# Sliding-window layer: projection and attention in one block, with two heads' scores among the query tiles

**Trace summary.** How to read it: one execution, slowest core, us unless ns; L and a number is a source line. 1 busy time by engine, 2 the same in 40 slices (tenths; PEclk the granted TensorE clock), 3 DMA queues, 4 the chain that set the end, 5 groups by cost and what they waited for, 6 DMA issues and landing times. The chain is left out here.

```text
span 1059.5 us, 15028 instructions; the slowest of 8 cores (1029.5 to 1059.5 us)
## 1 busy us (share of the span) xinstructions
PE 958.5 (90%) x6103; PEld 812.7 (77%) x6103; DVE 512.9 (48%) x1006; ACT 326.9 (31%) x623; POOL 275.0 (26%) x188
## 2 busy tenths in 40 slices
PE   5799995999999999999696999999998768899996
PEld 2566884786586576676596999999996747899995
DVE  1299656468867877640445444443223561322201
ACT  1223511263313323334434445544320041211101
POOL 0093670045332001110155444445440000000000
PEclk9899998799999999989888888888888886788898
DMA  8712116222112112222155244444452602566674
GB/s 192 221 47 64 55 45 194 86 61 65 56 47 74 41 39 84 86 73 90 48 185 199 78 161 160 160 135 162 151 192 71 208 1 101 183 242 243 225 247 138
DMA packets 38013, 129.99 MB, mean 123 GB/s; under 512 B 7408, under 2 KB 17684, under 8 KB 30552
## 3 DMA queue, kind: packets, MB, share of 16 engines
q1 hardware_dynamic: 32056, 111.20, 32.3%
q0 software_dynamic: 5888, 17.83, 5.6%
HBM read 127.35 MB, written 1.09 MB: 121 GB/s over the span
## 5 line engine op out<-in xcount | busy, mean ns | idle before, releaser
L904 PE MATMUL ps_bank<-sb_queries,sb_s_powers 97*128 97x260 f32 (+5 forms) x512 | 139.9, 391 | 7.5 <-ACT sb_s_powers L1048 3.8
L179 POOL TENSOR_TENSOR sb_trunk_weights_lo<-sb_stream_raw,sb_trunk_weights_hi 128x1024 fp32r<-128x1024 f32 (+2 forms) x46 | 113.7, 2472 | 113.6 <-ACT sb_trunk_weights_hi L172 113.6
L904 PEld LDWEIGHTS ps_bank<-sb_queries,sb_s_powers 97*128 97x128 f32 (+1 forms) x512 | 90.1, 193 | 39.1 <-issue 15.8
L188 PE MATMUL ps_bank<-sb_trunk_h_hi,sb_trunk_weights_lo 128*128 128x262 f32 x352 | 109.0, 310 | 7.1 <-POOL sb_trunk_h_lo L1485 7.1
L189 PE MATMUL ps_bank<-sb_trunk_h_hi,sb_trunk_weights_hi 128*128 128x262 f32 x352 | 107.9, 307 | 0.0
L190 PE MATMUL ps_bank<-sb_trunk_h_lo,sb_trunk_weights_hi 128*128 128x262 f32 x352 | 107.8, 306 | 0.0
L172 ACT CAST sb_trunk_weights_hi<-sb_stream_raw 128x2048 fp32r<-128x2048 f32 (+2 forms) x46 | 75.5, 1644 | 104.4 <-PE ps_bank L190 97.3
L179 DVE TENSOR_TENSOR sb_trunk_weights_lo<-sb_stream_raw,sb_trunk_weights_hi 128x1024 fp32r<-128x1024 f32 (+2 forms) x46 | 50.5, 1099 | 115.0 <-ACT sb_trunk_weights_hi L172 115.0
L331 POOL DMA_INDIRECT sb_stream_raw<-cache_T,sb_page_rows x64 | 73.0, 1141 | 103.8 <-PE ps_bank L832 63.6
L1525 PE MATMUL ps_bank<-sb_trunk_h,sb_stream_raw 128*128 128x132 f32 x704 | 96.7, 311 | 3.1 <-DVE sb_trunk_h L1614 3.1
L1525 PEld LDWEIGHTS ps_bank<-sb_trunk_h,sb_stream_raw 128*128 128x128 f32 x704 | 96.5, 224 | 3.3 <-issue 3.3
(11 more groups left out here) (376 smaller groups left out, 1788.3 us busy)
## 6 DMA issues: line engine op xcount, KB each, us to landing
sb_stream_raw<-f_w_gu SPq DMA_DIRECT2D x44, 1024.0 KB, 5.8
sb_stream_raw<-f_w_down SPq DMA_DIRECT2D x32, 704.0 KB, 4.6
sb_stream_raw<-e_w_out SPq DMA_DIRECT2D x8, 768.0 KB, 5.1
sb_stream_raw<-o_w_in SPq DMA_DIRECT2D x6, 1024.0 KB, 5.0
sb_stream_raw<-o_w_out SPq DMA_DIRECT2D x4, 1024.0 KB, 5.2
sb_e_w_in<-e_w_in SPq DMA_DIRECT2D x2, 1536.0 KB, 15.2
sb_e_w_in<-e_w_in SPq DMA_DIRECT2D x8, 256.0 KB, 6.7
sb_x_chunk<-x SPq DMA_DIRECT2D x2, 1024.0 KB, 11.1
```

The lines of the kernel that those rows point to most:

```text
L179: where.tensor_tensor(self.lo[:, n % self.RING, cols], self.stream.raw[:, n % SLOTS, cols], self.hi[:, n % self.RING, cols].bitcast(F32), ...
L188: self.nc.tensor.matmul(out, lo, x_hi, start=start, stop=False)
L904: mm = MM(out[:, c0:LT], kaug[0:rows, hh, kb * P:(kb + 1) * P], qaug[0:rows, h, c0:LT], start=True, stop=kb < 5)
```

**Starting point.**

| What | Value |
|---|---|
| Time, median of 3 runs | 1064.69 us (1058.52 to 1066.33) |
| Time of the profiled execution | 1061.27 us |
| Its span on the slowest core (core 3) | 1059.5 us |
| Spans of the eight cores | 1029.5 to 1059.5 us |
| TensorE matmul busy | 958.5 us (90%) |
| TensorE weight load busy | 812.7 us (77%) |
| VectorE busy | 512.9 us (48%) |
| ScalarE busy | 326.9 us (31%) |
| GpSimd busy | 275.0 us (26%) |

**Computes.**

```python
z = h @ o_w_in[li]                    # 1024 -> 1536 columns: 16 query, 4 key, 4 value heads of 64
q = partial_rope(q, pos)
k = partial_rope(k, pos)
s = jnp.einsum('nbqkgd,nbskd->nbkgqs', qb, kk).astype(f32) * SWA_SCALE
s = jnp.where(mask[None, :, None, None], s, NEG)      # a band of 128 keys back
p = sink_softmax(s, sink)             # a learned logit per head joins the denominator
o = jnp.einsum('nbkgqs,nbskd->nbqkgd', p, vv)
x = x + o.reshape(n, t, SWA_HEADS * SWA_HD) @ o_w_out[li]
```

**Modification.** The two blocks become one. The twelve tiles go through PSUM banks 4 and 5 alone, with semaphores of their own, and ScalarE copies them out instead of VectorE. The value tiles are turned after tile 6; the scores of units 0 and 1 are issued after tiles 7 and 9. The few tokens' steps are spread among the units, and their probabilities and outputs use banks 0 and 1. Three semaphores elsewhere in the program are merged into others. The load of the first three output weights stands behind the stores of keys and values in SyncE's queue.

```diff
-            t_z = tiles.take("D" * 12)
+            units = [(p, half) for p in range(2) for half in range(2)]
+            par_rows = (slice(0, HD), slice(HD, P))
+            m_of = [(q + 8) % 12 for q in range(12)]
+            turned_count = [sum(m_of[r] < 10 for r in range(q + 1)) for q in range(12)]
-                stream.free[s_in1 + q] = [(tiles.full, t_z + 2 * q + 2)]
+                stream.free[s_in1 + q] = [(z_full, 2 * q + 2)]
...
-                    stream.load(sp, s_in1 + SLOTS, s_out1 + SLOTS)
-                    sp.wait_ge(z_ready, 1)
+                    stream.load(sp, s_in1 + SLOTS, s_in1 + 6)
+                    sp.wait_ge(turned_in, 2)
+                    sp.wait_ge(z_out, 4)
                     store(sp, O["kT"].rearrange("c p t -> p c t"), z_k[:, :, HALO:SAMPLE + 1])
                     store(sp, O["vT"].rearrange("c p t -> p c t"), z_v[:, :, HALO:SAMPLE + 1])
+                    stream.load(sp, s_out1, s_out1 + SLOTS)
...
-                    for q in range(12):
-                        m = (q + 8) % 12
+                    def tile(q):
+                        m = m_of[q]
                         i = s_in1 + q // 2
                         c0 = 0 if m >= 8 else Q1
-                        out = tiles.fill(pe, t_z + q)
+                        if q >= 2:
+                            pe.wait_ge(z_out, q - 1)
                         if q % 2 == 0:
                             stream.open(pe, i)
                         for k in range(KD):
                             if q == 0:
                                 pe.wait_ge(h_ready, KD * hr0 + k + 1)
-                            mm = MM(out[:, 0:L - c0], stream.tile(i, q % 2 * KD + k), h[:, k, c0:L], start=k == 0, stop=k == KD - 1)
-                        tiles.filled(mm)
-                    pe.wait_ge(z_ready, 1)
-
-                    for b in range(2):
+                            mm = MM(bank[:, 4 + q % 2, 0:L - c0], stream.tile(i, q % 2 * KD + k), h[:, k, c0:L], start=k == 0, stop=k == KD - 1)
+                        mm.then_inc(z_full, 1)
+
+                    def v_turns():
+                        pe.wait_ge(z_out, 4)
+                        pe.wait_ge(v_cols, 1)
+                        for b in range(2):
+                            for c in range(2):
+                                mm = nc.tensor.transpose(bank[:, 6, b * 256 + c * P:b * 256 + (c + 1) * P], z_v[:, c, 4 + b * P:4 + (b + 1) * P], ident[:, :])
                         for c in range(2):
-                            mm = nc.tensor.transpose(bank[:, 6, b * 256 + c * P:b * 256 + (c + 1) * P], z_v[:, c, 4 + b * P:4 + (b + 1) * P], ident[:, :])
-                    for c in range(2):
-                        mm = nc.tensor.transpose(bank[0:4, SUMS, c * P:(c + 1) * P], zvx[:, c, :], ident[:, :])
-                    mm.then_inc(vt_done, 1)
+                            mm = nc.tensor.transpose(bank[0:4, SUMS, c * P:(c + 1) * P], zvx[:, c, :], ident[:, :])
+                        mm.then_inc(vt_done, 1)
+
+                    def few_scores():
+                        pe.wait_ge(few_q, 1)
+                        pe.wait_ge(v_read, 1)
+                        for p in range(2):
+                            for par, rows in enumerate(par_rows):
+                                mm = MM(bank[rows4[2 * p + par], 6 + par, 0:260], qx[rows, p, :], kx[rows, p, :], start=True, stop=True)
+                        mm.then_inc(few_pe, 1)
+
+                    def scores(j):
+                        p, half = units[j]
+                        if j == 0:
+                            pe.wait_ge(mask1, 1)
+                        pe.wait_ge(turned_in, turned_count[m_of.index(4 * p + 2 * half + 1)])
...
+                    def values(j):
+                        p, half = units[j]
+                        pe.wait_ge(ta1, j + 1)
+                        pe.wait_ge(td1, j + 1)
+                        if j >= 2:
+                            pe.wait_ge(o1, j - 1)
+                        else:
+                            pe.wait_ge(few_dve, 1)
...
+                    def few_turn():
+                        pe.wait_ge(few_dve, 2)
+                        pe.wait_ge(ex1, 3)
+                        for q, (k0, n) in enumerate(((0, P), (P, P), (2 * P, 4))):
+                            mm = nc.tensor.transpose(bank[0:n, 0, q * P:(q + 1) * P], sx[:, k0:k0 + n], ident[:, :])
+                        mm.then_inc(few_pe, 1)
+
+                    def few_values():
+                        pe.wait_ge(few_dve, 3)
+                        for p in range(2):
+                            for par, rows in enumerate(par_rows):
+                                d0, cols = p * P + par * HD, slice(32 * (2 * p + par), 32 * (2 * p + par) + 32)
+                                for q, (v, n) in enumerate(((vn[:, 0, d0:d0 + HD], P), (vc[:, d0:d0 + HD], P), (vx[:, d0:d0 + HD], 4))):
+                                    mm = MM(bank[rows, 1, p * 32:p * 32 + 32], v, px[0:n, q, cols], start=q == 0, stop=q == 2)
+                        mm.then_inc(few_pe, 1)
+
+                    for q in range(12):
+                        tile(q)
+                        if q == 6:
+                            v_turns()
+                        if q == 7:
+                            scores(0)
+                        if q == 9:
+                            scores(1)
+                    scores(2)
+                    few_scores()
+                    turn(0)
+                    scores(3)
+                    turn(1)
+                    values(0)
+                    turn(2)
+                    values(1)
+                    few_turn()
+                    turn(3)
+                    few_values()
+                    values(2)
+                    values(3)
+
+                @block.scalar
+                def _(act):
+                    def tile_out(q):
+                        m = m_of[q]
+                        n = L if m >= 8 else L1
+                        dst = z_v[:, m - 10, :] if m >= 10 else z_k[:, m - 8, :] if m >= 8 else z_q[:, m, :]
+                        act.wait_ge(z_full, q + 1)
+                        nc.scalar.copy(dst, bank[:, 4 + q % 2, 0:n]).then_inc(z_out, 1)
+
+                    def exponential(j, heads):
...
+                    for q in range(10):
+                        tile_out(q)
+                    exponential(0, (0, 1))
+                    tile_out(10)
+                    exponential(0, (2, 3))
+                    tile_out(11)
+                    exponential(1, (0, 1, 2, 3))
+                    for j in range(4):
+                        turned(j)
+                        if j == 0:
+                            few_exponential()
+                        if j + 2 < 4:
+                            exponential(j + 2, (0, 1, 2, 3))
+                        outputs(j)
...
+                    dve.wait_ge(swa_in, 96)
+                    V.tensor_copy(mask_r[:, :], maskf[:, :]).then_inc(mask1, 1)
                     dve.wait_ge(rots_in, 16)
-                    for q in range(12):
-                        m = (q + 8) % 12
-                        src = tiles.drain(dve, t_z + q)
-                        if m >= 10:
-                            tiles.drained(V.tensor_copy(z_v[:, m - 10, :], src[:, 0:L]), t_z + q)
-                            continue
+
+                    def rotated(q):
+                        m = m_of[q]
                         n, c0 = (L, 0) if m >= 8 else (L1, Q1)
                         zt = z_k[:, m - 8, :] if m >= 8 else z_q[:, m, :]
-                        tiles.drained(V.tensor_copy(zt, src[:, 0:n]), t_z + q)
-                        dve.wait_ge(tiles.empty["D"], tiles.rank[t_z + q] + 1)
+                        dve.wait_ge(z_out, q + 1)
                         V.tensor_tensor(z1[:, 0:n], zt, rots[:, 0, c0:c0 + n], ALU.mult)
                         ch.link(V.stream_shuffle(zs[:, 0:n], zt, swap8))
                         ch.link(V.tensor_tensor(zs[:, 0:n], zs[:, 0:n], rots[:, 1, c0:c0 + n], ALU.mult))
                         ch.link(V.tensor_tensor(zt, z1[:, 0:n], zs[:, 0:n], ALU.add))
-
...
-            with nc.Block() as block:
...
-                    scores(0)
-                    scores(1)
-
-                    pe.wait_ge(few_dve, 2)
...
-                    pe.wait_ge(few_dve, 4)
-                    turn(0)
-                    for j in range(4):
-                        if j + 2 < 4:
-                            scores(j + 2)
-                        if j + 1 < 4:
-                            turn(j + 1)
-                        values(j)
-
...
+                        dve.sem_inc(turned_in, 1)
+
+                    def few_keys():
+                        V.tensor_copy(kx[:, :, 0:P], z_k[:, :, 4:4 + P])
+                        dve.wait_ge(z_out, 4)
+                        for dst, src, at in ((kx, z_k, 2 * P), (zvx, z_v, 0)):
+                            V.tensor_copy(dst[:, :, at:at + 2], src[:, :, 2:4])
```

(140 more changed lines are left out.)

66 lines of the change are left out of this document (21 added, 45 removed).

**Forecast.** It took TensorE to bound the tiles, then a serial chain of TensorE, VectorE and ScalarE; 16 - 5 - 1, about 10 us less, gave 1054 us, with a range of 1046 to 1062 us.

**Outcome.** The kernel now needs 1.1% less time.

The changed kernel took 1051.51 us in the median of 4 runs (1049.06 to 1055.41) against 1065.07 us (1058.52 to 1066.33, 4 runs) before: a ratio of 0.9888, with a 95% interval of 0.985 to 0.9927, so about 12 us less.

What follows compares the result with a forecast made beforehand.

Steps and rivals of the forecast that it cites:

- What goes from the gap: Between the last query tile's copy and unit 0's first turn: 20.2 us shrink to about 4, so 16 us go.
- What comes back in the tiles: In the twelve tiles, TensorE full: scores of two units and turned values lengthen them by about 5 us.
- What comes back in the units: From first turn to last values, 20.0 us: few tokens' chain adds 1 us, as unit 2's scores come earlier.
- The sum: Over the whole stage: 16 - 5 - 1, about 10 us less.
- The other side: Among the tiles, TensorE's clock falls from 0.81 to 0.5: 22 us more, about 1077 us; slower by over 1%: chance 0.06.

**Why the prediction was right, and where its terms were off.**

The stage in question runs from the first projection tile to the trunk's first product. It is cut in three: the tiles, the gap from the last tile's end to the first turn (the transposition of unit 0's probabilities), and the units, from there to the end of the last product with values. The kernel became about 12 us faster (0.9888 of the time, interval 0.985 to 0.9927), and the main cause is this: the serial work and waiting between the last projection tile and the first turn fell from 21.5 to 4.7 us in the mean of the cores, and only 4.2 us of it came back in the tiles and 1.2 us in the units.

**What goes from the gap: 16 us forecast.** On core 3 it was 15.6 us (20.3 to 4.7), in the mean of the cores 16.8. The remaining work, a rotation, the few queries' copies and one normalisation, was put at 4 us and took 4.7. The size was right, the list was short by one step: VectorE takes unit 1's maximum ahead of that rotation, which starts at 844.99 and not when the copy ends at 843.8.

**What comes back in the tiles: 5 us forecast.** This is the term that was off: the turned values and the scores of two units were put among the tiles, and TensorE had no room there. On core 3 the tiles grew by 2.5 us, from 35.0 to 37.5. The inserted work held TensorE for about 4.3 us: 0.8 for the turned values, 1.8 and 1.7 for the scores of two units (829.67 to 830.46, 832.53 to 834.33, 837.95 to 839.65). The prediction had put unit 0's scores at 3 us, by the 1.84 us of their head products in the kernel before, and allowed for a higher clock in the second unit alone. Those rows stood right behind the meeting of the engines, where the granted clock was 0.50 to 0.58 (846.5 to 850.5 us); among the tiles both units ran faster. The tiles' own products then took 33.2 instead of 35.0 us, in a stretch whose granted clock was 0.87 and not 0.81. In the mean of the cores the growth was 4.2 us, close to the inserted work.

**What comes back in the units: 1 us forecast.** It was 1.2 us in the mean (21.3 to 22.5), but this 1 us is the difference of two larger terms, a cost of the few tokens' steps and a saving by unit 2's scores, which moved ahead of the first turn. The prediction named both and saw neither at its size, so that 1 us came out is luck. On the second chip, with the few tokens' steps put back ahead of the first turn and all else as changed, the units took 16.1 us; with the steps among them, 22.5. So the steps cost 6.4 us there, and 5.5 us of saving hid them: from 21.6 us before to 20.4 with the blocks joined alone, and from there to 16.1 with the scores and maxima in their new order.

**The sum: 10 us forecast.** Core 3's stage lost 12.5 us; the missing 2.5 are those of the tiles. The mean stage lost 11.5: 16.8 less in the gap, 4.2 more in the tiles, 1.2 more in the units.

**The other side**, a clock that falls among the tiles from 0.81 to 0.5, didn't occur: it rose to 0.87.

**The parts of the change.** On the second chip the stage fell from 75.8 to 63.8 us. Joining the blocks alone, with the few tokens ahead of the first turn and the scores behind the tiles as before, brought 7.4 us. Of these, about 3.2 are a wait that the prediction had only as a meeting of the engines: at the end of the first block SyncE waited for the stores of keys and values to land in HBM (4.0 to 5.8 us from the value store's issue to its landing over the cores of the kernel before there), and every engine waited for SyncE. With this wait alone taken out of the kernel before (on another chip), TensorE's idle time at the meeting fell from 4.85 us in the mean of the cores (4.0 to 5.8) to 1.35 us on each, the meeting itself cost about 0.3 us, and the gap fell from 22.2 to 18.7. The Trainium skill, "DMA: Bandwidth & Descriptors", section "Anatomy of one DMA — SWDGE (gpsimd) path", states for DMAs issued through GpSimd a fixed cost of about 2.0 us each, most of it the receipt of the write, heaviest when the target is HBM. SyncE issues this store, so the figure is not that of its path; the traces here show a small store to be slow to land as well, with more than that figure. The other 4.2 us of the join were not taken apart; the few keys' copies and the turned values that left the gap are the likely part. Setting the few tokens' steps among the units, and no longer ahead of the first, brought 4.0 us with the scores among the tiles, and 5.1 without, where unit 2's scores also moved ahead of the first turn. The scores among the tiles brought nothing: 63.8 us with them, 63.3 with only them behind the tiles (tiles 3.2 us shorter, gap 3.7 longer, units 0.9 shorter); between the two kernels that do the few tokens first it is 67.8 with and 68.4 without, and there unit 2's scores also stand earlier. TensorE is full during the tiles (37.99 of 38 us busy), so these products lengthen them about as much as they shorten the gap. The prediction counted the shorter gap and the longer tiles as two terms and didn't see that for the scores they cancel.

**What to carry to other kernels.**

Where all engines meet, look at what the last one of them waited for: here it was the landing of a store that nothing in the next block read, and the wait for it could stand at the end of the program, for about 3 us less. Moving products into a stage that TensorE already fills pays only by what it frees behind that stage beyond their own time; price both sides before counting a gain, and price the products at the clock of the stage that they go to. A side chain taken off the front of a pipeline is paid for behind it if it uses the engines that set the pipeline's pace: here it cost 10.7 us ahead of the units and still 6.4 us among them.

**What the runs showed of the hardware.**

- Landing of a small store that SyncE issues: the value store took 3.6 to 5.1 us from issue to landing over the cores of the kernel before on the first chip, and 4.0 to 5.8 us on the second. Where a block ends by waiting for it, all engines stand for the rest of that time; without the wait they met in about 0.3 us (812.54 to 812.85 us on core 3).
- The clock's share in a serial stretch is not small. In the changed kernel's core 3 on the first chip the eight products with values took 1.08 us at 869.69, in a stretch of 869 to 872 us with a granted clock of 0.97; in the kernel before 1.97 us at 879.82, where the granted clock of the stretches 875 to 880 and 880 to 885 us was 0.50, the lower of the two levels (1.2 GHz). TensorE had waited 3.1 us for VectorE ahead of the turn at 874.99 that precedes them.
- What stays open: why the granted clock among the tiles of core 3 was 0.87 after and 0.81 before (0.87 and 0.85 in the mean of the cores). Other cores' tiles grew by about the inserted work, so that it is a matter of this core's two executions was not ruled out.
